# Two routers on turned rows of x, seven weight chunks outside the ring, and identity products while experts are chosen

**Profiler page.** The page is one execution under the profiler, slowest core; times in us unless marked ns, Lnnn a source line. Parts: engine busy times, 40 slices in busy tenths (PEclk is TensorE's granted clock), DMA queues, the critical chain, the costliest instruction groups (busy, mean ns, idle before and its releaser), DMA issues.

```text
span 2293.9 us, 30349 instructions
## 1 busy us (share of the span) xinstructions
PE 1917.8 (84%) x12174; PEld 1048.4 (46%) x12174; DVE 507.8 (22%) x1047; ACT 281.2 (12%) x568; POOL 97.6 (4%) x127
## 2 busy tenths in 40 slices
PE   6999998857676777676777777699999799999998
PEld 3686776742222222222222222488788544444443
DVE  3224563330000000000000000243441312222222
ACT  3123331010000000000000000121530100000001
POOL 1012211000000000000000000000100000000000
PEclk9999998857767776767777777799999899999999
DMA  8214556069999999999999999433336699999997
GB/s 339 92 37 166 208 199 230 16 269 418 422 422 421 422 422 422 422 421 422 422 422 422 422 422 422 161 132 134 129 124 231 251 420 421 421 422 422 422 421 293
DMA packets 102752, 728.90 MB, mean 318 GB/s; under 512 B 11440, under 2 KB 11920, under 8 KB 16144
## 3 DMA queue, kind: packets, MB, share of 16 engines
q1 hardware_dynamic: 99504, 717.04, 76.9%
q10 hardware_dynamic: 3168, 10.72, 1.3%
HBM read 726.62 MB, written 1.10 MB: 317 GB/s over the span
## 4 chain that ended last, share of the span: by engine, by line
PE 58%; DMA 34%; DVE 3%; ACT 2%; issue 2%; SPq 1%; POOL 0%; DVEq 0%; ACTq 0%; POOLq 0%
DMA ring<-in_w_down 18%; PE psum L726 9%; PE psum L865 7%; DMA ring<-in_w_up 6%; PE psum L760 4%; DMA ring<-in_w_gate 4%; PE psum L1191 3%; PE psum L494 3%; PE psum L508 3%; DMA ring<-in_w_mod 3%; PE psum L737 2%; PE psum L705 2%; DMA ring<-in_moe_w 2%; PE psum L536 2%; PE psum L1180 2%; PE psum L1125 2%
## 5 line engine op out<-in xcount | busy, mean ns | idle before, releaser
L508 PE MATMUL psum<-ring,main 128*32 128x512 f32 x2048 | 299.2, 724 | 82.3 <-DMA ring<-in_w_up 38.2
L527 PE MATMUL psum<-ring,main 128*32 128x512 f32 x1024 | 185.8, 843 | 94.0 <-DMA ring<-in_w_down 81.8
L726 PE MATMUL psum<-ring,main 128*64 128x512 f32 x1024 | 226.4, 594 | 2.7 <-ACT main L822 1.4
L508 PEld LDWEIGHTS psum<-ring,main 128*32 128x32 f32 x2048 | 62.2, 124 | 300.1 <-issue 135.7
L865 PE MATMUL psum<-main,ring 128*128 128x256 f32 x768 | 169.2, 380 | 0.0
L865 PEld LDWEIGHTS psum<-main,ring 128*128 128x128 f32 x768 | 145.9, 190 | 21.7 <-issue 0.5
L726 PEld LDWEIGHTS psum<-ring,main 128*64 128x64 f32 x1024 | 73.4, 137 | 150.6 <-issue 150.5
L527 PEld LDWEIGHTS psum<-ring,main 128*32 128x32 f32 x1024 | 30.3, 135 | 230.9 <-DMA ring<-in_w_down 187.4
L494 PE MATMUL psum<-main 128*128 128x32 f32 x512 | 111.3, 399 | 25.7 <-DVE main L559 25.7
L494 PEld LDWEIGHTS psum<-main 128*128 128x128 f32 x512 | 109.1, 328 | 47.0 <-DVE main L559 47.0
L569 DVE TENSOR_TENSOR main<-main,psum 128x512 f32<-128x512 f32 x16 | 11.0, 688 | 514.1 <-ACT main L587 514.1
(11 more groups left out here) (423 smaller groups left out, 1977.5 us busy)
## 6 DMA issues: line engine op xcount, KB each, us to landing
ring<-in_moe_w SPq DMA_DIRECT2D x192, 1024.0 KB, 16.8
ring<-in_w_gate SPq DMA_DIRECT2D x128, 1024.0 KB, 26.0
ring<-in_w_up SPq DMA_DIRECT2D x128, 1024.0 KB, 26.5
ring<-in_w_down SPq DMA_DIRECT2D x128, 1024.0 KB, 23.3
ring<-in_w_mod SPq DMA_DIRECT2D x48, 1024.0 KB, 6.9
ring<-in_w_in SPq DMA_DIRECT2D x36, 1024.0 KB, 4.9
ring<-in_w_out SPq DMA_DIRECT2D x8, 1024.0 KB, 5.6
ring<-in_w_rnn_out SPq DMA_DIRECT2D x8, 640.0 KB, 4.0
```

The source lines that it names most:

```text
L508: last = mm(psum[32 * j:32 * j + 32, b, :], xg1[:, k, :], slot(n % SLOTS)[:, 512 * j:512 * j + 512], start=k == 0, stop=k == KT - 1)
L527: last = mm(psum[q:q + 32, BANK_Y, :], hidT[:, P * (f % 4) + 32 * (f // 4):P * (f % 4) + 32 * (f // 4) + 32], w[:, r, 512 * g:512 * g + 51 ...
L726: last = nc.tensor.matmul(psum[CAP2 * u:CAP2 * u + CAP2, b, :], xg2[:, 4 * h + k, CAP2 * u:CAP2 * u + CAP2], w[u][:, k, :], start=h == 0 a ...
```

**Starting point.**

| what | value |
|---|---|
| median of three runs | 2298.18 us (2296.14 to 2299.16) |
| profiled execution, its own time | 2295.71 us |
| its span | 2293.9 us |
| TensorE busy | 1917.8 us (84%) |
| VectorE busy | 507.8 us (22%) |
| ScalarE busy | 281.2 us (12%) |
| GpSimd busy | 97.6 us (4%) |
| moved | 728.90 MB, mean 318 GB/s |

**Computes.**

```python
# block 1
x_lat = x_lat + m_lat[2] * (mix_lat @ w_out[l])
h_lat = modulate(rmsnorm(x_lat, norm2_g[l]), m_lat[3], m_lat[4])      # h*(1+scale)+shift
x_lat = x_lat + m_lat[5] * expert_choice_ffn(h_lat, w_router[l], w_gate[l], w_up[l], w_down[l])

def expert_choice_ffn(h, w_router, w_gate, w_up, w_down):             # 16 experts, 32 tokens each
    aff = jax.nn.softmax((h @ w_router).astype(F32), axis=-1)
    gate, idx = lax.top_k(jnp.swapaxes(aff, 1, 2), cap)
    xg = jax.vmap(lambda hb, ib: hb[ib])(h, idx)
    hid = silu(einsum('becd,edf->becf', xg, w_gate)) * einsum('becd,edf->becf', xg, w_up)   # d 1024, f 2048
    y = einsum('becf,efd->becd', hid, w_down) * gate[..., None]
    ...                                                               # added back to the tokens

# block 2
h = h + g1[:, None, :] * mix
u2 = modulate_2(h, norm2_g[l], sh2, sc2)
h = h + g2[:, None, :] * hier_moe(u2, ...)      # group softmax, then top 2 of 8 experts; 32 experts of 1024 x 512
return rmsnorm_2(h, final_g)
```

**Change tried.** Both routers now work on x itself: their weights are multiplied by (1 + scale) times the gain, the root of each token multiplies the logits afterwards, and the shift's share is a bias worked out by a few narrow products. So x is turned as soon as a half row of it is complete, and the normalised rows are made beside that, in two steps. Squares are taken by half rows. Router weights, rows and gain are asked for ahead of the first chunks, on the same queue. Four more chunks of block 1's first expert and three of block 2's first pair go to buffers outside the ring, whose slots then take chunks of the next expert or pair. TensorE multiplies the identity into banks that nobody reads while VectorE chooses tokens or experts. Some buffers are laid over others for it. The core of the diff:

```diff
+SPARE1, SPARE2 = 4, 3
+        def moe1_chunk(pe, e, n):
+            if isinstance(e, int) and e == 0 and SLOTS <= n < SLOTS + SPARE1:
+                pe.wait_ge(spare_loaded[n - SLOTS], 16)
+                return spare1[n - SLOTS]
+            s = n % SLOTS
+            first = isinstance(e, int) and e == 0
+            fewer = 0 if first or s >= SPARE1 else 16
+            pe.wait_ge(loaded[s], 32 * e + 16 * (base1[s] + n // SLOTS + 1) - fewer)
+            return slot(s)
...
+        def moe2_chunk(pe, j, n):
+            if isinstance(j, int) and j == 0 and n >= 12 - SPARE2:
+                pe.wait_ge(spare_loaded[n - 12 + SPARE2], 32)
+                return spare2[n - 12 + SPARE2]
+            pe.wait_ge(loaded[n], 16 * j + 16 * (base2[n] + (n < 12 - SPARE2)))
+            return slot(n)
...
+        def keep_running(o, n):
+            for _ in range(n):
+                nc.tensor.matmul(o[:, 256:512], ident, cst[:, 0:256], start=True, stop=True)
...
             for c in range(4):
                 project_out2(0, c)
+            shift_router2()
             project_out2(1, 0)
+            for g in range(2):
+                turn_x2(0, g)
+            shift_sum2()
             project_out2(1, 1)
-            turn_u2(0)
+            route2(0)
             project_out2(1, 2)
-            route2(0)
+            route2_sum(0)
             project_out2(1, 3)
-            route2_sum(0)
-            turn_u2(1)
+            for g in range(2):
+                turn_x2(1, g)
             route2(1)
             route2_sum(1)
             o = banks.new("pos2")
             pe.wait_ge(*banks.free("pos2"))
+            keep_running(o, 8)
             pe.wait_ge(masks_ready, 1)
...
+            keep_running(banks.tile(("rt2", 1)), 2)
...
+            def turn_x(t, g):
+                o = banks.new(("h2T", t, g))
+                pe.wait_ge(*banks.free(("h2T", t, g)))
+                pe.wait_ge(x1_ready, 2 * t + g + 1)
                 for c in range(4):
-                    project_mix(t, c, LATE)
+                    last = flip(o[:, P * c:P * c + P], x[:, t, P * (4 * g + c):P * (4 * g + c) + P])
+                last.then_inc(banks.when_full(("h2T", t, g)), 1)
...
+            for c in range(4):
+                project_mix(0, c, LATE)
+            shift_router()
+            project_mix(1, 0, LATE)
+            project_mix(1, 1, LATE)
+            shift_sum()
+            for g in range(2):
+                turn_x(0, g)
+            project_mix(1, 2, LATE)
+            project_mix(1, 3, LATE)
+            route(0)
+            turn_x(1, 0)
+            route_sum(0)
+            turn_x(1, 1)
+            route(1)
+            route_sum(1)
...
+            keep_running(o, 12)
             for i in range(2):
                 pe.wait_ge(choice_ready, i + 1)
...
+            keep_running(banks.tile("affT"), 3)
...
             sp.wait_ge(mixers_done, 1)
+            sp.dma_start(w_rt, A["w_router"]).then_inc(wrt_loaded, 16)
+            for b in range(2):
+                sp.wait_ge(mod_rows_stored[b], 16)
+            for i in (1, 2):
+                v = ROW_OF[i]
+                sp.dma_start(rows[:, i, :], mod_rows[0:1, D * v:D * v + D].to_broadcast([P, D])).then_inc(rows_loaded[0], 16)
+            sp.dma_start(gain, A["norm2_g"].to_broadcast([P, D])).then_inc(gain_loaded, 16)
             for n in range(FRONT, SLOTS):
                 moe1_load(sp, 0, n)
             for n in range(FRONT):
                 sp.wait_ge(*banks.full(last_user[holder1[n]]))
                 moe1_load(sp, 0, n)
-            for n in range(SLOTS, 24):
+            sp.wait_ge(*banks.read_out(("mixT", 1)))
+            for c in range(4):
+                sp.wait_ge(*banks.full(last_user[("w_out", c)]))
+            for n in range(SLOTS, SLOTS + SPARE1):
+                moe1_load(sp, 0, n, spare=True)
+            for n in range(SPARE1):
+                sp.wait_ge(m_chunk_used, n + 1)
+                moe1_load(sp, 1, n)
+            for n in range(SLOTS + SPARE1, 24):
                 sp.wait_ge(m_chunk_used, n - SLOTS + 1)
                 moe1_load(sp, 0, n)
...
+            for n in range(12 - SPARE2, 12):
+                moe2_load(sp, 0, n, spare=True)
+            for n in range(12 - SPARE2, 12):
+                moe2_load(sp, 1, n)
```

More of the change, by code:

```diff
@@ L314, in build @@
         loaded = [sem(f"slot{s}_loaded") for s in range(SLOTS)]
+        spare_loaded = [sem(f"spare{s}_loaded") for s in range(SPARE1)]
         stream1 = [("w_mod", c) for c in range(8)] + [("w_in", c) for c in range(11)] + \
@@ L439, in build @@
         cursor.update(block_start)
-        moe = take(KT * 2 * S)
-        rows = take(4 * D).rearrange("p (i d) -> p i d", i=4)
+        spare1 = [take(WORDS) for _ in range(2)]
+        rows = take(3 * D).rearrange("p (i d) -> p i d", i=3)
         h2 = take(NT * D).rearrange("p (t d) -> p t d", t=NT)
@@ L445, in build @@
         gain = take(D)
+        rt_part = take(NT * P).rearrange("p (t n) -> p t n", t=NT)
+        rt_shift, rt_bias, gain_fm, rstat, junk = take(P), take(32), take(KT), take(32), take(512)
+        take(D - NT * P - P - 32 - KT - 32 - 512)
         gated_out = take(512)
@@ L453, in build @@
         pg_tm = take(64).rearrange("p (i t e) -> p i t e", i=2, t=NT)
-        rstat = take(32)
+        take(32)
+        moe = take(128 + 256 + KT * CAP1 + S)
         assert cursor["main"] <= front1_end["main"] - 768 * 2 - 512
+        spare1 += [take(WORDS) for _ in range(2)]
         onehot = moe[:, 0:128].rearrange("p (t s) -> p t s", t=NT)
         gated = moe[:, 128:384].rearrange("p (t s) -> p t s", t=NT)
-        sgate, hid, hidT, ysb = (moe[:, 896 + 512 * i:1408 + 512 * i] for i in range(4))
-        spread = moe[:, 2944:3200]
+        sgate, hid, hidT, ysb = (h2T_flat[:, 512 * i:512 * i + 512] for i in range(4))
+        spread = moe[:, 640:640 + S]
         xg1 = moe[:, 384:640].rearrange("p (k s) -> p k s", k=KT)
@@ L661, in build @@
         hbias = [relu.rearrange("p i n -> p (i n)"), ckvf]
[L663 removed]
+        cursor["main"] = relu_start
+        spare2 = [take(WORDS)]
+        gain2_row = take(D)
+        assert cursor["main"] == moe2_start
         rows2 = take(4 * D).rearrange("p (i d) -> p i d", i=4)
         u2 = take(NT * D).rearrange("p (t d) -> p t d", t=NT)
[L666 to L667 removed]
+        u2T_flat = take(KT * S)
+        u2T = u2T_flat.rearrange("p (k t) -> p k t", k=KT)
+        spare2 += [take(WORDS) for _ in range(2)]
+        mix_part = take(512 + NT * P)
         w_rt2 = take(KT * 64).rearrange("p (k e) -> p k e", k=KT)
[L669 removed]
+        rt2_part = mix_part[:, 512:512 + NT * P].rearrange("p (t n) -> p t n", t=NT)
         lg = take(NT * (NG2 + E2)).rearrange("p (t e) -> p t e", t=NT)
@@ L674, in build @@
         rs2 = take(64)
+        rt2_shift, rt2_bias, gain2_fm, junk2 = take(P), take(NG2 + E2), take(KT), take(512)
         flag = take(1).bitcast(I32)
@@ L720, in up2 @@
                 n = 4 * h + 2 * m
-                w = [slot(n + u).rearrange("p (k n) -> p k n", k=4) for u in range(2)]
-                for u in range(2):
-                    pe.wait_ge(loaded[n + u], 16 * j + 16 * (base2[n + u] + 1))
+                w = [moe2_chunk(pe, j, n + u).rearrange("p (k n) -> p k n", k=4) for u in range(2)]
                 for k in range(4):
@@ L752, in down2 @@
                 n = 8 + 2 * q
-                w = [slot(n + u).rearrange("p (r n) -> p r n", r=2) for u in range(2)]
-                for u in range(2):
-                    pe.wait_ge(loaded[n + u], 16 * j + 16 * (base2[n + u] + 1))
+                w = [moe2_chunk(pe, j, n + u).rearrange("p (r n) -> p r n", r=2) for u in range(2)]
                 for c in range(2):
@@ L1022, in project_out2, with shift_router2, shift_sum2, turn_x2 @@
                 last_user[("w_out_2", c)] = key
[L1024 to L1031, removed]
+            def shift_router2():
+                o = banks.new("rt2_shift")
+                pe.wait_ge(*banks.free("rt2_shift"))
+                pe.wait_ge(wrt_loaded, 32)
+                for k2 in range(4):
+                    for j in range(2):
+                        k = 2 * k2 + j
+                        last = mm(o[64 * j:64 * j + 64, 0:1], w_rt2[:, k, :], mfm[:, 1, 0, 3 * KT + k:3 * KT + k + 1], start=k2 == 0, stop=k2 == 3)
+                last.then_inc(banks.when_full("rt2_shift"), 1)
+            def shift_sum2():
+                o = banks.new("rt2_bias")
+                pe.wait_ge(*banks.free("rt2_bias"))
+                pe.wait_ge(*banks.read_out("rt2_shift"))
+                mm(o[:, 0:NG2 + E2], rt2_shift, K2("sum_experts_2"), start=True, stop=True).then_inc(banks.when_full("rt2_bias"), 1)
+            def turn_x2(t, g):
+                o = banks.new(("u2T", t, g))
+                pe.wait_ge(*banks.free(("u2T", t, g)))
+                pe.wait_ge(x3_ready, 2 * t + g + 1)
+                for c in range(4):
```

(113 more changed lines are left out.)

226 lines of the change are left out of this document (114 added, 112 removed).

**Forecast.** The first loop was taken as bound by its weight stream, the second as nearly tied between TensorE and transfers, with TensorE's start deciding. 2298.2 - 18.6 - 7 = 2273 us, range 2264 to 2284 us.

**After the run.** Change in run time: -1.0%.

The changed kernel takes 2273.89 us (median of 5 runs, 2267.99 to 2280.01) against 2296.14 us of the kernel before in the same comparison (5 runs, 2292.48 to 2299.16): ratio 0.990, 95% interval 0.9879 to 0.9921, so 22 us are gone. Its profiled execution took 2267.99 us, with a span of 2266.1 us.

What follows compares the result with a forecast made beforehand.

Steps and rivals of the forecast that it cites:

- the pause ahead of the first loop: Before block 1's expert loop: the weight stream's idle 18.6 us would close entirely, a gain of 18.6 us.
- the second block: Before the second expert loop: TensorE would start sooner, a gain of 7 us.
- The router's earlier start: Before the first loop: without the 16.24 us gain-row wait, 15 us sooner, first used chunk near 496 us.
- The four spare chunks: First loop: four chunks outside the ring would carry the stream 9.9 us further, to about 504 us.
- squares, root and scaling: Second router's chain, from 1797.66 to 1803.15 us: the new order would take off these 5.5 us.
- under 1 us: Before the second loop: the added small products would take back under 1 us of the gain.
- The 1 to 2 us: Before the second loop: a warmer TensorE would add 1 to 2 us of gain.
- The three spares of that loop: Second loop: three spare chunks alone would bring about 1 us, as TensorE and transfers nearly tie.
- The feared way to a slower kernel: Second loop: TensorE's granted clock falls from 1.00 to 0.94, adding 29 us, ending near 2302 us; slower given 0.02.

**Why the prediction was right, and where its steps were not.**

**The main cause.** The gain comes from the pause of the weight stream ahead of the first loop of experts, which ends because the first router starts sooner. That loop is bound by its stream (422 GB/s from 530 to 1380 us), so each us in which no chunk may be asked for is one at its end. Before, the first expert gave its first slot back (a slot is one of twelve places for chunks of 1 MB) 56.9 us after the first request behind the mixers, while the ring of twelve slots and the rows beside it lasted some 38 us: a pause of 18.6 us. Changed, the slot comes back at 38.2 us, and 2.3 us of pause are left. With router weights, rows and gain asked for late and no spare chunks the slot came at 50.3 us, the pause was 11.8 us and the end 10.2 us later (median 2282.30 us in place of 2273.89 us). The first loop was done after 962.1, 955.4 and 943.8 us at pauses of 18.6, 11.8 and 2.3 us, and in all eight traces that time less the pause is 940.7 to 943.6 us.

**The sum was forecast as 18.6 us for the pause ahead of the first loop and 7 us for the second block.** The total of 2273 us met the measured 2273.89 us. The parts are 17.0 us up to the output projection of block 2, 3.8 us from there to the second loop's first gather, and 1.8 us from that gather on, by the traces counted from the first request behind the mixers: 22.6 us. The first loop itself was done 18.3 us sooner, of which the pause gave 16.3 us. From 2298.2 us, the median that the forecast began with, that would be 2275.6 us; the comparison's own median for the kernel before was 2 us lower, so part of the close match is luck.

**The router's earlier start, forecast at 15 us, was 18.7 us.** The forecast let the projections, which fill TensorE until about 470 us before, limit it, and gave the identity products nothing here. Without these products, and all else as changed, the slot came at 41.9 us, 15.0 us sooner than before; the other 3.7 us are theirs, as the first expert's gather took 7.01 us without them and 3.73 us with them. That the 15 us came out so well is luck too: the projections ended 10.5 us after the first request and not 14.1 us as before, so they did not hold the start where the forecast had them. With the rows asked for first and all else as before, the slot came at 47.0 us; with the new router and the identity products but the rows late (and no spares), at 50.3 us; with both, at 38.2 us. These are no clean halves. Before, VectorE waited for the gain row; with the new router and late rows TensorE waited 7.9 us for the router's weights amid its projections, so the new order of the router depends on the early loads. The cost of late rows is read directly: the gain row took 16.2 us to land when it was asked for on ScalarE's queue beside the chunks and 8.0 us ahead of them, the router's weights 18.4 and 2.4 us. The Trainium skill says in "DMA: Bandwidth & Descriptors", section "Issuing engines are not separate DMA queues", that transfers started by different engines run on the same 16 DMA engines and interleave. By that rule another engine's queue gives small loads no lane of their own; the trace agrees, as both queues together moved 419 GB/s around 475 us, no more than one queue's 422 in the loop.

**The four spare chunks were to carry the stream for 9.9 us, and that step failed.** The forecast counted them as one of two parts that close the pause. But with the first slot back at 38 us the twelve chunks and the rows reach nearly that far alone; by the forecast's own figures, first slot near 496 us and the twelve chunks in by 494 us, only some 2 us were left for them. Without the four spares the pause was 0.4 us, the median 2269.69 us, and the end in the trace some 3 us sooner than the changed kernel's. The spares carried only where the router was late: then they took 6.0 us off the end (1826.7 to 1820.7 us), of the 10.6 us by which they shortened the first pause.

**What the forecast did not see: spares borrow.** Their freed ring slots take chunks of the second expert, so the first expert's last chunks arrive four places later, and when it ends only eight slots can be filled before the second expert's first product frees one. That made a second pause, 2.3 us in the changed kernel, 1.0 us without the second loop's spares, 3.8 us without the identity products and 4.0 us with late rows; no kernel without the four spares has it.

**The second block, forecast at 7 us, gave 5.5 us.** The forecast took squares, root and scaling, 5.5 us, off the chain. From the squares to the choice of experts it is 4.0 us in place of 9.4 us, so 5.4 us went, but mostly others. Squares, root and scaling still lie ahead of the choice, as VectorE scales the rows before it chooses, and take 4.0 us in place of 5.5 us. What left is the turn and the product behind it, 3.9 us, which now run beside them (the product ended at 1780.5 us, the scaling at 1780.7 us). That 5.4 us met 5.5 us is luck. The small products and turns among the last projections lengthened that stretch from 30.1 to 31.0 us, about the "under 1 us" of the forecast, and the squares began 0.6 us later behind it, which was not in it. The 1 to 2 us that identity products were to save here by keeping TensorE's clock up did not come: the second loop's first gather took 5.45 us against 5.35 us, and without the identity products 5.59 us. In two other kernels, one with late rows and one without the second loop's spares, it took 3.81 us with the same identity products; but these had begun at the lower clock and took 5.4 us in place of 3.7 us, so that the work behind them on TensorE waited and the gather began 1.5 us later. The three spares of that loop were given about 1 us; from the end of the first gather to the end of the kernel it is 473.4 us with them and 475.3 us without them, as before, so they gave 1.9 us.

**The feared way to a slower kernel did not happen.** The forecast's strongest rival had the second loop's granted clock fall from 1.00 to 0.94; it stayed at 1.00 with and without identity products. These only shift a few us behind them: the first expert's gather takes 3.73 us with them, at a granted clock of 1.00, and 7.01 us without, at 0.50, but the spares hid most of the slot's 3.7 us (the end came 1.8 us later in the trace), and the median without them was 2272.19 us. The Trainium skill, "TensorE: Matmul & The Clock Gate", section "What's actually happening", has the array's clock set by how busy the array has been, with half rate after idling; the two lengths and clocks of that gather agree with it. What they might be worth without spares was not tried.

**What to carry to other kernels.**

Where a loop is bound by its weight stream, look at the last moment ahead of it at which nothing may be asked for: the length of that pause is the gain to be had, and what ends it is the first use of a chunk. Shorten the path to that use first (small loads ahead of the large ones, products on raw data with the scaling moved behind them); more buffers are worth something only for as long as the path is still longer than the ring lasts, and slots filled ahead for the next round can make a pause one round later. Products that only keep TensorE's clock up pay where that engine's next work is what the end waits for, and they delay it where they run at the lower clock themselves and last beyond the moment at which that work is ready.

**What the runs showed of the hardware that was not expected.**

The work up to the mixers' end, the same in every kernel here, took between 449.6 and 468.4 us, a spread of 19 us, almost as large as the gain. In the trace where the mixers ended at 468.1 us TensorE's granted clock was 0.80 from 300 to 350 us and the mean up to the mixers' end 0.92; in the one where they ended at 449.6 us these were 1.00 and 0.96. Medians of few runs blur a difference of 3 us here. Stretches counted from one and the same event in each trace are sharper, as long as no such work lies within them: the mixers of block 2, also the same in all, took 348.8 to 354.7 us.

The second block's gather took 3.81 us in two traces and 5.45 us in three, with the same instructions ahead of it. In the one kind the granted clock rose from 0.5 to 1.00 within the identity products ahead of it, in the other it was 1.00 within them and fell to 0.50 within the gather; from the squares to the end of the gather it is 15.6 us in the one kind and 15.8 us in the other, next to the same.
